# A hybrid decoder layer on eight cores: down-projection with the gated tokens stationary and whole rows of w_down streamed, and the last norm row by row

## The chip, the cores and the metric

The kernel runs on the 8 cores of one Trainium2 chip, as one program on every core. Time is device time in microseconds (us) of the slowest core, and lower is better. Engines are called PE (TensorE, matmuls; PEld are its weight loads), DVE (VectorE), ACT (ScalarE), POOL (GpSimd) and SP (SyncE, which here issues the DMAs). PSUM is the memory of 8 banks of 128 x 512 words into which PE writes, and out of which DVE and ACT read.

## The reference

One decoder layer over 2048 tokens of width 1024, cut to what the change touches (D_MODEL 1024, D_FF 2816):

```python
def conv_gated_ffn(h, w_up, conv_w, conv_b, w_down):
    z = h @ w_up                                  # (S, 2*D_FF)
    zp = jnp.pad(z, ((0, 0), (CONV_WIDTH - 1, 0), (0, 0)))
    zc = conv_b
    for k in range(CONV_WIDTH):
        zc = zc + zp[:, k:k + S] * conv_w[k]
    g, u = jnp.split(zc, 2, axis=-1)
    return (jax.nn.silu(g) * u) @ w_down

# per layer, after the input projection and the three head groups gave y (S, 1024):
y = rmsnorm(y.reshape(B, S, 16, 64), mix_norm_g)  # per head
x = x + y @ w_o
x = x + conv_gated_ffn(rmsnorm(x, norm2_g), w_up, conv_w, conv_b, w_down)
return rmsnorm(x, final_g)
```

## The kernel before

Each core owns two blocks of 128 tokens (256 tokens, `OWN`), and with the two halo tokens ahead of each block 260 (`TOK`). Up to the attention's end it streams keys and values of all tokens; that part takes some 330 us and is not changed. Everything after it is held transposed: partitions are 128 columns of the model width (8 chunks, `KD`) or of the feed-forward width (22 chunks, `NF`), and tokens lie along the free dimension.

Every fp32 product of the projections is made of three fp32r matmuls. Both factors are split into a high part, which ACT writes by a rounding copy (`wd_hi`, `up_hi`, `g_hi`), and a low part, which DVE or POOL writes as the difference (`wd_lo`, `up_lo`, `g_lo`). `split_products` (L211) issues high x high, high x low and low x high; its lines 214 to 216 are all that the profile shows of such a product, so that one tells them apart by tile names. A matmul is named out<-moving,stationary.

The stages after the attention are:

- heads: squares of y per head (`y_sq`), 16 small matmuls a group of heads (`sum_heads`, L2026), mean on DVE, inverse root by `pow` on POOL (`inverse_heads`, L892 and L893: two own blocks and the halo in three instructions), spread by DVE copies, transposed back by PE (`turn_heads`, L2047), then the output projection with w_o.
- up: 44 products `up(i)` of 24 matmuls with 260 moving tokens each, i even for the gate and odd for the other half of chunk i // 2. Raw weights come in by 512 KB, go through ACT, and are split by DVE for the i in `DVE_UP` and by POOL else. The second norm is applied late: `up(0)` and `up(1)` run on unnormed tokens, then the sum of squares, `pow` on POOL (L978, L979), a spread on DVE (L1707, L1708), and a transpose on PE (L2172) give `rstd2`, by which DVE scales every `up(i)` in its bank. `up(i)` uses one of six banks (z, turned, proj, two each), in turns.
- down: for each of 8 output chunks `dc` 66 matmuls with 128 x 128 of w_down stationary and the 256 gated tokens moving, into one of the two `turned` banks. Per chunk two loads of 704 KB, two high copies (L1281), two low parts (L1741), a residual add on DVE (L1762), a square (L1303) and a scaled copy (L1305) on ACT, and an add of squares on POOL (L963).
- last norm: two small sums over partitions on PE (L2140), mean (L1768), `pow` on POOL (L985), spread (L1770), transpose (L2194), four multiplies (L1775), four stores of 256 KB (L768).

The order on each engine is the order of the code, written out by hand; semaphores alone tie the engines together. SP issues its DMAs in code order too and waits for a buffer ahead of each.

## Time and profile before

| | |
|---|---|
| median of 2 runs | 586.79 us (586.78 to 586.80) |
| the profiled execution | 585.84 us |
| its span on the slowest core (core 5) | 584.0 us |
| spans of the other cores | 577.5 to 583.5 us |
| PE busy | 566.8 us, 97% |
| DVE, ACT, POOL busy | 394.8, 316.1, 296.0 us |
| mean granted clock, core 5 | 0.936 (cores 0 and 1: 0.960) |

The span is the time from the first to the last instruction of a core; 1.84 us of the execution lie around it. All rows are of core 5. The granted clock is the share of TensorE's full clock of 2.4 GHz that it was given. In its stages, up runs from about 369 to 511.6 us, down from 511.6 to 575.2 us, and the last norm from there to the end.

### The profile page before, as it was taken

The numbers are of one execution on the slowest core, as the hardware profiler recorded it, in microseconds if no ns is written. First come the engines' busy times: TensorE is split into PE (matmuls) and PEld (weight loads), VectorE is DVE, ScalarE is ACT, GpSimd is POOL, SyncE is SP. The second block draws the span as 40 slices with busy tenths as digits, with TensorE's granted clock in tenths as the row PEclk, the third lists the DMA queues.
The fourth block names the chain that finished last, engine by engine and source line by source line (L and its number), as shares of the span: only waits on it lengthen the run. The fifth ranks groups of instructions, "written<-read, shape, count | busy, mean of one in ns | idle before, by whom it ended". The sixth has DMA issues, their size and how long they took to land.

```text
span 584.0 us, 11151 instructions; the slowest of 8 cores (577.5 to 584.0 us)
## 1 busy us (share of the span) xinstructions
PE 566.8 (97%) x4140; PEld 539.9 (92%) x4140; DVE 394.8 (68%) x678; ACT 316.1 (54%) x594; POOL 296.0 (51%) x319
## 2 busy tenths in 40 slices
PE   7999999999999999999999999999999999999995
PEld 6899998999999898999988789989999999999994
DVE  2979869795757797576679867666566665564342
ACT  5776485544545465654458545456565656444430
POOL 4633577341515374664635765639777777401110
PEclk8998899999999999999999889888888888999998
DMA  8986945252525344140314237527765555035601
GB/s 214 330 254 177 216 128 146 89 141 77 116 88 113 100 109 109 39 107 2 74 37 147 73 109 219 200 55 262 238 222 195 180 167 185 1 102 197 199 1 72
DMA packets 34740, 80.18 MB, mean 137 GB/s; under 512 B 6528, under 2 KB 15104, under 8 KB 34560
## 3 DMA queue, kind: packets, MB, share of 16 engines
q1 hardware_dynamic: 34688, 79.49, 45.7%
q8 instruction: 33, 0.54, 0.4%
q14 instruction: 19, 0.16, 0.1%
HBM read 68.45 MB, written 1.05 MB: 119 GB/s over the span
## 4 chain that ended last, share of the span: by engine, by line
PE 80%; issue 7%; POOL 4%; DVE 4%; ACT 2%; DMA 2%; SPq 1%; POOLq 0%; DVEq 0%
PE proj L214 12%; PE proj L216 12%; PE proj L215 12%; PE turned L214 7%; PE turned L215 7%; PE turned L216 7%; PE z L214 4%; PE z L215 4%; PE z L216 4%; PE z L1863 3%; PE turned L1884 3%; POOL gate L844 2%; DMA w_raw<-in_w_first 2%; PE y_acc L1903 1%; PE y_acc L1900 1%
## 5 line engine op out<-in xcount | busy, mean ns | idle before, releaser
L967 POOL TENSOR_TENSOR up_lo<-up_raw,up_hi 128x1024 fp32r<-128x1024 f32 x28 | 67.3, 2411 | 27.5 <-ACT up_hi L1238 27.2
L214 PE MATMUL proj<-x_hi,wk_hi 128*128 128x256 f32 x256 | 74.7, 292 | 0.7 <-DVE wk_lo L1323 0.7
L215 PE MATMUL proj<-x_lo,wk_hi 128*128 128x256 f32 x256 | 72.7, 284 | 0.0
L216 PE MATMUL proj<-x_hi,wk_lo 128*128 128x256 f32 x256 | 72.7, 284 | 0.0
L838 POOL COPY carry<-keep 128x2 f32<-128x2 f32 (+1 forms) x56 | 10.5, 188 | 96.1 <-DVE keep L1399 52.7
L214 PE MATMUL proj<-wv_hi,x_hi 128*128 128x512 f32 x128 | 52.6, 411 | 0.0
L216 PE MATMUL proj<-wv_hi,x_lo 128*128 128x512 f32 x128 | 50.6, 395 | 0.0
L214 PEld LDWEIGHTS proj<-x_hi,wk_hi 128*128 128x128 f32 x256 | 49.4, 193 | 1.1 <-DVE wk_lo L1323 0.8
L215 PE MATMUL proj<-wv_lo,x_hi 128*128 128x512 f32 x128 | 50.3, 393 | 0.0
L215 PE MATMUL turned<-g_lo,wd_hi 128*128 128x256 f32 x176 | 50.0, 284 | 0.0
L216 PE MATMUL turned<-g_hi,wd_lo 128*128 128x256 f32 x176 | 50.0, 284 | 0.0
L214 PE MATMUL turned<-g_hi,wd_hi 128*128 128x256 f32 x176 | 50.0, 284 | 0.0
L215 PEld LDWEIGHTS proj<-x_lo,wk_hi 128*128 128x128 f32 x256 | 49.4, 193 | 0.0
L216 PEld LDWEIGHTS proj<-x_hi,wk_lo 128*128 128x128 f32 x256 | 49.4, 193 | 0.0
L794 POOL TENSOR_TENSOR x_lo<-x_raw,x_hi 128x512 fp32r<-128x512 f32 x30 | 38.7, 1294 | 20.1 <-ACT x_hi L1019 20.1
L1418 DVE TENSOR_TENSOR att<-turned,att 128x512 fp32r<-128x512 f32 x48 | 32.3, 673 | 13.8 <-ACT att L1091 13.8
L844 POOL TENSOR_TENSOR gate<-keep,gate 128x512 f32<-128x512 f32 (+1 forms) x36 | 41.1, 1140 | 0.0
L1080 ACT ACTIVATE gate<-z 128x512 f32<-128x512 f32 (+1 forms) x36 | 20.6, 572 | 36.2 <-PE z L1863 33.9
L214 PE MATMUL z<-x_hi,up_hi 128*128 128x260 f32 x128 | 38.3, 299 | 0.0
L216 PE MATMUL z<-x_hi,up_lo 128*128 128x260 f32 x128 | 38.1, 298 | 0.0
L215 PE MATMUL z<-x_lo,up_hi 128*128 128x260 f32 x128 | 38.1, 298 | 0.0
L1741 DVE TENSOR_TENSOR wd_lo<-wd_raw,wd_hi 128x1408 fp32r<-128x1408 f32 x16 | 27.4, 1750 | 12.9 <-ACT wd_hi L1281 12.9
(322 smaller groups left out, 1962.9 us busy)
## 6 DMA issues: line engine op xcount, KB each, us to landing
up_raw<-in_w_up SPq DMA_DIRECT2D x30, 512.0 KB, 4.8
wd_raw<-in_w_down SPq DMA_DIRECT2D x16, 704.0 KB, 5.6
x_raw<-in_x_tiles SPq DMA_DIRECT2D x28, 256.0 KB, 3.5
x_tok<-in_x_tokens SPq DMA_DIRECT2D x14, 512.0 KB, 4.1
up_raw_more<-in_w_up SPq DMA_DIRECT2D x14, 512.0 KB, 4.5
w_raw<-in_w_first SPq DMA_DIRECT2D x11, 512.0 KB, 10.1
k_t<-k_hi SPq DMA_DIRECT2D x32, 128.0 KB, 2.4
k_t<-k_lo SPq DMA_DIRECT2D x32, 128.0 KB, 2.4
```

Source lines behind the costliest of these rows:

```text
L214: pe.matmul(out, sh, mh, start=first and i == 0, stop=False)
L215: pe.matmul(out, sh, ml, start=False, stop=False)
L216: mm = pe.matmul(out, sl, mh, start=False, stop=last and i == n - 1)
L794: pool.tensor_tensor(x_low(X)[:, ks, 0:w], x_raw(X, q), x_high(X)[:, ks, 0:w].bitcast(F32), ALU.subtract).then_inc(xlo_done, 1)
L838: pool.tensor_copy(carry_of(n), m["keep"][0:r, n % RING, 0:w, 0]).then_inc(carried, 1)
L844: pool.tensor_tensor(g, m["keep"][0:r, n % RING, 0:w, 1:TW + 1], g, ALU.mult).then_inc(weighted, 1)
L967: pool.tensor_tensor(m["up_lo"][:, i % 4], up_raw(i).rearrange("p (k f) -> p k f", k=KD), m["up_hi"][:, i % 4].bitcast(F32), ALU.subtract) ...
L1080: act.activation(m["gate"][0:r, n % RING, 0:w], zz, ACT.Sigmoid).then_inc(gate_done, 1)
L1418: dve.tensor_tensor(att_columns(r, 1, own), turned[r % 2][:].rearrange("p (c t) -> p c t", t=P), att_columns(r, 0, own).bitcast(F32), ALU. ...
L1741: dve.tensor_tensor(m[f"wd_lo{dc % 2}"][:, fs], m["wd_raw"][:, dc % 2].rearrange("p (f d) -> p f d", f=NF)[:, fs], m[f"wd_hi{dc % 2}"][:, ...
L1863: mm = pe.matmul(out, m["q_t"][:, h, a, own], k_t[T % 2][:, h], start=a == 0, stop=a == 1)
L1884: mm = pe.transpose(bank[:, (2 * c + x) * P:(2 * c + x + 1) * P], gate[:, x, keys], ident[:])
```

## The change

The down-projection is turned around. The stationary operand is now 128 gated tokens of one chunk (`g_hi`, `g_lo`), and the moving operand half a row block of w_down, 128 x 512. The output has tokens on partitions, and four banks (`y_acc`, `misc`, both `turned`) hold two token blocks by two halves of the width. All 22 chunks `f` are accumulated in them, so that a row block of w_down (128 x 1024, 512 KB) is loaded, split and used once. The residual gets into the banks first, by 16 transposes on PE (`turn_residual`). The last four rows (`LAST_ROWS`) are done for block 0 first, then for block 1.

The last norm is then a sum along the free dimension: ACT squares a bank with an accumulator (`square_out`), DVE adds the two halves and the epsilon (`mean_out`), POOL takes the power of one column, DVE multiplies the bank by it and by the broadcast gain `g_bc` (`finish`), and SP stores, for each block apart. `g_bc` is loaded during the attention. Beside it:

- three raw buffers of one row each (`WD_RAWS`), ten homes of split rows (`WD_SLOTS`); a home is written again when its row has been used (`rows_used`).
- up: DVE also splits the weights of `up(5)`, ahead of the spread of the second norm, `up(3)` runs ahead of the transposes of that norm, and ACT makes the high part of `up(6)` ahead of `rstd2`.
- heads: the halo of both blocks is one block of 4 rows (`HEAD_ROWS`), squares are written by two ACT instructions, one `pow` of 128 x 12 replaces three, 12 small sums a group replace 16, 3 transposes a chunk of heads replace 4.

```diff
-DVE_UP = (0, 2, 4)
+DVE_UP = (0, 2, 4, 5)
...
+DW = 512
+WD_SLOTS = 10
+WD_RAWS = 3
+LAST_ROWS = 4
...
+HEAD_ROWS = [P] * NBLK + [NHALO]
...
-            def load_down(dc, part):
-                if dc >= 2:
-                    sp.wait_ge(wd_split, 2 * (dc - 2) + part + 1)
-                cs = slice(part * NF // 2 * P, (part + 1) * NF // 2 * P)
-                sp.dma_start(m["wd_raw"][:, dc % 2, cs], io["w_down"][dc][:, cs]).then_inc(wd_loaded[2 * (dc % 2) + part], 16)
+            def load_down(p):
+                if p >= WD_RAWS:
+                    sp.wait_ge(wd_split, p - WD_RAWS + 1)
+                sp.dma_start(m["wd_raw"][:, p % WD_RAWS], io["w_down"][p]).then_inc(wd_loaded[p % WD_RAWS], 16)
...
-                for b in range(BPT):
-                    pool.tensor_tensor(m["y_stat"][:, 1, b, cols], m["y_stat"][:, 0, b, cols], m["minus_half"][:, 0:w], ALU.pow).then_inc(head_pow, 1)
-                pool.tensor_tensor(m["y_stat_halo"][:, 1, :, cols], m["y_stat_halo"][:, 0, :, cols], m["minus_half"][0:HALO, 0:NBLK * w].rearrange("p (b c) -> p b c", b=NBLK), ALU.pow).then_inc(head_pow, 1)
+                pool.tensor_tensor(m["y_stat"][:, 1, :, cols], m["y_stat"][:, 0, :, cols], m["minus_half"][:, 0:3 * w].rearrange("p (b c) -> p b c", b=NBLK + 1), ALU.pow).then_inc(head_pow, 1)
...
+            def high_d(p):
+                act.wait_ge(wd_loaded[p % WD_RAWS], 16 * (p // WD_RAWS + 1))
+                if p == 4:
+                    act.wait_ge(wu_split_dve, len(DVE_UP))
+                    act.wait_ge(wu_split_pool, len(POOL_UP))
+                if p == 6:
+                    act.wait_ge(up_done, 2 * NF)
+                if p >= WD_SLOTS:
+                    act.wait_ge(rows_used, p - WD_SLOTS + 1)
+                act.activation(wd_home(p, 0), m["wd_raw"][:, p % WD_RAWS], ACT.Copy).then_inc(wd_high, 1)
+
+            def square_out(half, b):
+                act.wait_ge(down_done, 2 * b + half + 1)
+                act.activation(m["y_out"][:, b, half * DW:(half + 1) * DW], down_bank(half, b)[:], ACT.Square, scale=D ** -0.5,
+                               accum_out=m["x3_stat"][:, half, b:b + 1]).then_inc(x3_squared, 1)
...
             dve.tensor_scalar(m["x2_stat_halo"][:, 0], misc[0:HALO, 68:72:2], 1.0 / D, EPS, ALU.mult, ALU.add).then_inc(mean2_done, 2)
+            low_up(5)
             dve.wait_ge(pow2_done, 2)
...
+            def mean_out(b):
+                dve.wait_ge(x3_squared, 2 * b + 2)
+                dve.tensor_scalar(m["x3_stat"][:, 3, b:b + 1], m["x3_stat"][:, 0, b:b + 1], m["x3_stat"][:, 1, b:b + 1], EPS, ALU.add, ALU.add).then_inc(mean3_done, 1)
+
+            def finish(b):
+                if b == 0:
+                    dve.wait_ge(gf_loaded, 16)
+                dve.wait_ge(pow3_done, b + 1)
+                for half in range(2):
+                    cols = slice(half * DW, (half + 1) * DW)
+                    dve.scalar_tensor_tensor(out=m["y_out"][:, b, cols], in0=down_bank(half, b)[:], scalar=m["x3_stat"][:, 4, b:b + 1], in1=m["g_bc"][:, cols],
+                                             op0=ALU.mult, op1=ALU.mult).then_inc(out_ready, 1)
...
+            def turn_residual(half, b):
+                for q in range(4):
+                    pe.matmul(down_bank(half, b)[:, q * P:(q + 1) * P], own_block(m["x2"][:, 4 * half + q], b), ident[:],
+                              is_transpose=True, start=q == 0, stop=False)
+
+            def down(f, blocks):
+                pe.wait_ge(wd_split, f + 1)
+                pe.wait_ge(g_split, f + 1)
+                for b in blocks:
+                    tokens = slice(b * P, (b + 1) * P)
+                    for half in range(2):
+                        cols = slice(half * DW, (half + 1) * DW)
+                        mm = split_products(pe, down_bank(half, b)[:], [(m["g_hi"][:, f, tokens], m["g_lo"][:, f, tokens], wd_home(f, 0)[:, cols], wd_home(f, 1)[:, cols])],
+                                            first=False, last=f == NF - 1)
+                        if f == NF - 1:
+                            mm.then_inc(down_done, 1)
+                return mm
...
+            for f in range(NF - LAST_ROWS):
+                mm = down(f, (0, 1))
+                if f < NF - WD_SLOTS:
+                    mm.then_inc(rows_used, 1)
+            for b in range(NBLK):
+                for f in range(NF - LAST_ROWS, NF):
+                    down(f, (b,))
```

How the order changes at three places follows, each before and after.

PE at the end of up and the start of down, before (z is the bank of `up(43)`):

```order
L215 MATMUL z<-x_lo,up_hi 128x260
L216 MATMUL z<-x_hi,up_lo 128x260
L214 MATMUL turned<-g_hi,wd_hi 128x256 [waits wd_split,g_split,conv_done]
L215 MATMUL turned<-g_lo,wd_hi 128x256
L216 MATMUL turned<-g_hi,wd_lo 128x256
```

The same place now:

```order
L220 MATMUL z<-x_lo,up_hi 128x260
L221 MATMUL z<-x_hi,up_lo 128x260
L2191 MATMUL turned<-ident,x 128x128 [waits conv_done,g_split]
L2191 MATMUL turned<-ident,x 128x128 x7
L219 MATMUL y_acc<-wd_hi_a,g_hi 128x512 [waits g_split,wd_split]
L220 MATMUL y_acc<-wd_lo_a,g_hi 128x512
L221 MATMUL y_acc<-wd_hi_a,g_lo 128x512
L219 MATMUL turned<-wd_hi_a,g_hi 128x512
```

Eight transposes of the residual stand ahead of the first product, moving and stationary have changed places, and the bank changes every three matmuls. The other eight transposes stand between `up(4)` and `up(5)`.

DVE at the end of down and in the last norm, before:

```order
L1741 TENSOR_TENSOR wd_lo<-wd_raw,wd_hi 128x1408 [waits wd_high] x2
L1762 TENSOR_TENSOR x<-turned,x 128x2x128 [waits down_done] x2
L1768 TENSOR_SCALAR x_stat<-misc 128x2 [waits x3_summed]
L1770 COPY x_spread<-x_stat 128x256 [waits pow3_done]
L1775 TENSOR_TENSOR y_out<-y_out,y_acc 128x512 [waits x3_scaled,bc3_done]
L1775 TENSOR_TENSOR y_out<-y_out,y_acc 128x512 x3
```

The same place now (wd_lo_a is one of the three regions with homes of split rows):

```order
L1761 TENSOR_TENSOR wd_lo_a<-wd_raw,wd_hi_a 128x1024 [waits wd_high] x2
L1766 TENSOR_SCALAR x_stat<-x_stat 128x1 [waits x3_squared]
L1775 SCALAR_TENSOR_TENSOR y_out<-y_acc,x_stat,g_bc 128x512 [waits pow3_done,gf_loaded]
L1775 SCALAR_TENSOR_TENSOR y_out<-turned,x_stat,g_bc 128x512
L1766 TENSOR_SCALAR x_stat<-x_stat 128x1 [waits x3_squared]
L1775 SCALAR_TENSOR_TENSOR y_out<-misc,x_stat,g_bc 128x512 [waits pow3_done]
L1775 SCALAR_TENSOR_TENSOR y_out<-turned,x_stat,g_bc 128x512
```

The residual adds are gone from DVE, and so are the spread and PE's transpose; the block that ends last has one tiny instruction and two of 128 x 512.

DVE in the second norm, at the start of up, before:

```order
L1674 TENSOR_TENSOR up_lo<-up_raw_more,up_hi 128x1024 [waits wu_high]
L1704 TENSOR_SCALAR x_stat<-misc 128x2 [waits x2_summed]
L1705 TENSOR_SCALAR x_stat_halo<-misc 2x2
L1707 COPY x_spread<-x_stat 128x256 [waits pow2_done]
L1708 COPY x_spread_halo<-x_stat_halo 2x256
```

The same place now:

```order
L1727 TENSOR_SCALAR x_stat<-misc 128x2 [waits x2_summed]
L1728 TENSOR_SCALAR x_stat_halo<-misc 2x2
L1697 TENSOR_TENSOR up_lo<-up_raw_more,up_hi 128x1024 [waits wu_high]
L1731 COPY x_spread<-x_stat 128x256 [waits pow2_done]
L1732 COPY x_spread_halo<-x_stat_halo 2x256
```

The low part of `up(5)` has come over from POOL and stands between the mean and the spread.

PE at the same place, before (the bank turned is that of `up(2)` and of `up(3)`):

```order
L216 MATMUL turned<-x_hi,up_lo 128x260
L2172 MATMUL y_acc<-ident,x_spread 128x128 [waits spread2_done]
L2172 MATMUL y_acc<-ident,x_spread 128x128
L2172 MATMUL y_acc<-ident,x_spread_halo 128x2 x2
L214 MATMUL turned<-x_hi,up_hi 128x260 [waits x2_done,wu_split_pool]
```

Now (proj is the bank of `up(4)`):

```order
L221 MATMUL turned<-x_hi,up_lo 128x260
L2215 MATMUL y_acc<-ident,x_spread 128x128 [waits spread2_done]
L2215 MATMUL y_acc<-ident,x_spread 128x128
L2215 MATMUL y_acc<-ident,x_spread_halo 128x2 x2
L219 MATMUL proj<-x_hi,up_hi 128x260 [waits y_normed,wu_split_dve]
```

The transposes stand one `up(i)` later.

## Rows read from the trace of the kernel before

**Rows 1.** Windows; columns: PE, PEld, DVE, ACT, POOL busy, clock, DMA share, GB/s

```profile
100.00:120.00 20.00, 20.00 (x147) 18.84 (x146) 15.78 (x25) 8.69 (x20) 7.96 (x11) 1.00 0.37 109
...
391.70:500.00 108.30, 108.30 (x817) 108.29 (x817) 66.71 (x143) 65.66 (x107) 84.77 (x36) 0.82 0.59 196
500.00:511.60 11.60, 11.60 (x98) 11.60 (x98) 7.15 (x16) 5.63 (x10) 4.21 (x2) 0.99 0.00 0
511.60:575.20 63.60, 63.60 (x531) 63.60 (x530) 27.27 (x26) 23.51 (x30) 4.82 (x7) 0.98 0.34 115
```

**Rows 2.** Timeline around down, all engines; columns: start us, us, instruction, idle before

```profile
511.62 0.28 PE L214 MATMUL turned<-g_hi,wd_hi 128*128 128x256 f32 x1
...
515.22 3.15 DVE L1741 TENSOR_TENSOR wd_lo<-wd_raw,wd_hi 128x1408 fp32r<-128x1408 f32 x2
...
575.07 0.28 PE L216 MATMUL turned<-g_hi,wd_lo 128*128 128x256 f32 x1
```

**Rows 3.** Timeline of PE, single matmuls of 512 and of 260 columns

```profile
103.96 0.39 PE L216 MATMUL proj<-wv_hi,x_lo 128*128 128x512 f32 x1
...
105.80 0.39 PE L215 MATMUL proj<-wv_lo,x_hi 128*128 128x512 f32 x1
...
496.06 0.30 PE L214 MATMUL turned<-x_hi,up_hi 128*128 128x260 f32 x1
...
499.26 0.30 PE L214 MATMUL turned<-x_hi,up_hi 128*128 128x260 f32 x1
```

**Rows 4.** Timeline of the last norm, all engines

```profile
575.39 0.42 DVE L1762 TENSOR_TENSOR x<-turned,x 128x256 f32<-128x256 f32 x1 [7.49 <-PE turned L216]
...
576.96 0.16 DVE L1768 TENSOR_SCALAR x_stat<-misc 128x2 f32<-128x2 f32 x1 [1.15 <-PE misc L2140]
577.20 0.72 POOL L985 TENSOR_TENSOR x_stat<-x_stat,minus_half 128x2 f32<-128x2 f32 x1 [8.03 <-DVE x_stat L1768]
...
578.78 2.48 DVE L1775 TENSOR_TENSOR y_out<-y_out,y_acc 128x512 f32<-128x512 f32 x4 [0.53 <-PE y_acc L2194]
```

**Rows 5.** Groups of instructions by line and shape; columns: busy us, mean ns

```profile
L1091 ACT ACTIVATE att<-turned 128x512 fp32r<-128x512 f32 x48 | 28.2, 588 | 0.0
L1741 DVE TENSOR_TENSOR wd_lo<-wd_raw,wd_hi 128x1408 fp32r<-128x1408 f32 x16 | 27.4, 1750 | 12.9 <-ACT wd_hi L1281 12.9
L1281 ACT ACTIVATE wd_hi<-wd_raw 128x1408 fp32r<-128x1408 f32 x16 | 21.3, 1367 | 0.0
L1370 DVE SCALAR_TENSOR_TENSOR v_t<-proj,rcol,v_t 128x512 fp32r<-128x512 f32 x16 | 11.8, 737 | 13.3 <-ACT v_t L1059 13.3
...
L1029 ACT ACTIVATION_READ_ACCUMULATOR x_tok<-x_tok 128x1 f32 x14 | 2.7, 190 | 0.0
```

**Rows 6.** Timeline of the heads, PE and then POOL

```profile
319.43 0.60 PE L1884 MATMUL turned<-ident,gate 128*128 128x128 f32 x4
319.87 1.38 PE L2026 MATMUL misc<-head_sel,y_sq 128*128 128x2 f32 x16
...
327.21 2.38 POOL L892 TENSOR_TENSOR y_stat<-y_stat,minus_half 128x4 f32<-128x4 f32 x2
...
331.16 1.97 POOL L892 TENSOR_TENSOR y_stat<-y_stat,minus_half 128x4 f32<-128x4 f32 x2
```

**Rows 7.** Timeline of the second norm and the first gated chunk

```profile
378.01 2.46 DVE L1707 COPY x_spread<-x_stat 128x256 f32<-128x256 f32 x1 [1.49 <-POOL x_stat_halo L979]
...
380.72 0.44 PE L2172 MATMUL y_acc<-ident,x_spread 128*128 128x128 f32 x2 [1.47 <-DVE x_spread_halo L1708]
...
388.90 0.41 DVE L1733 TENSOR_TENSOR g_lo<-z,g_hi 128x256 fp32r<-128x256 f32 x1
...
389.25 7.23 POOL L967 TENSOR_TENSOR up_lo<-up_raw,up_hi 128x1024 fp32r<-128x1024 f32 x3 [8.93 <-ACT up_hi L1238]
```

**Rows 8.** The page's DMA issues; columns: count, KB each, median us to landing

```profile
wd_raw<-in_w_down SPq DMA_DIRECT2D x16, 704.0 KB, 5.6
...
w_raw<-in_w_first SPq DMA_DIRECT2D x11, 512.0 KB, 10.1
```

More of the change, by code:

```diff
@@ L365, in memory @@
     assert last <= y_sb0
-    t, _ = lay(nc, b0, [("wd_hi1", [P, NF, P], F32R), ("wd_lo1", [P, NF, P], F32R), ("y_out", [P, KD, OWN], F32)])
+    t, last = lay(nc, b0, [("wd_hi_b", [P, 2, 2 * DW], F32R), ("wd_lo_b", [P, 2, 2 * DW], F32R)])
+    m.update(t)
+    assert last <= starts(b0, up)[1]
+    t, last = lay(nc, starts(b0, up)[1], [("wd_hi_c", [P, 4, 2 * DW], F32R), ("wd_lo_c", [P, 4, 2 * DW], F32R)])
+    m.update(t)
+    assert last <= gate0
+    t, _ = lay(nc, pre["w_raw_more"], [("g_bc", [P, D], F32), ("y_out", [P, NBLK, D], F32)])
     m.update(t)
@@ L759, in _ @@
                 if i in (12, 18, 24, 30):
-                    n = i // 6 - 2
-                    load_down(n // 2, n % 2)
-            for dc in range(2, KD):
-                load_down(dc, 0)
-                load_down(dc, 1)
-            for half in range(4):
-                cs = slice(2 * half, 2 * half + 2)
-                sp.wait_ge(out_done, half + 1)
-                sp.dma_start(io["out"][:, cs], m["y_out"][:, cs]).then_inc(out_stored, 16)
-            sp.wait_ge(out_stored, 64)
+                    load_down(i // 6 - 2)
+            for p in range(4, NF):
+                load_down(p)
+            sp.wait_ge(out_ready, 2)
+            sp.dma_start(io["out"][0], m["y_out"][:, 0]).then_inc(out_stored, 16)
+            sp.wait_ge(out_ready, 3)
+            sp.dma_start(io["out"][1][:, 0:DW], m["y_out"][:, 1, 0:DW]).then_inc(out_stored, 16)
+            sp.wait_ge(out_ready, 4)
+            sp.dma_start(io["out"][1][:, DW:D], m["y_out"][:, 1, DW:D]).then_inc(out_stored, 16)
+            sp.wait_ge(out_stored, 48)
         @block.gpsimd
@@ L981, in _ @@
                 low_up(i)
-            for dc in range(KD - 1):
-                sum_squares(dc, x3_squared, x3_summed, slice(0, OWN))
-            pool.wait_ge(mean3_done, 1)
-            pool.tensor_tensor(m["x3_stat"][:, 1, 0:2], m["x3_stat"][:, 0, 0:2], m["minus_half"][:, 0:2], ALU.pow).then_inc(pow3_done, 1)
+            for b in range(NBLK):
+                pool.wait_ge(mean3_done, b + 1)
+                pool.tensor_tensor(m["x3_stat"][:, 4, b:b + 1], m["x3_stat"][:, 3, b:b + 1], m["minus_half"][:, 0:1], ALU.pow).then_inc(pow3_done, 1)
         @block.scalar
@@ L1249, in _ @@
                     high_up(dc - 3)
-            for i in range(2, 6):
+            for i in range(2, 7):
                 high_up(i)
@@ L2044, in turn_heads @@
                         pe.wait_ge(y_normed, 5)
-                    for b, w in enumerate(BLOCK_ROWS):
-                        src = m["head_spread"][:, b, cs] if b < NBLK else m["head_spread_halo"][:, b - NBLK, cs]
-                        mm = pe.transpose(own_block(bank[:, 0:TOK], b), src.rearrange("t h e -> t (h e)"), ident[0:w, 0:w])
+                    for b, w in enumerate(HEAD_ROWS):
+                        src = m["head_spread"][0:w, b, cs]
+                        out = own_block(bank[:, 0:TOK], b) if b < NBLK else two(bank[:, 0:TOK])[:, :, 0:HALO]
+                        mm = pe.transpose(out, src.rearrange("t h e -> t (h e)"), ident[0:w, 0:w])
                     mm.then_inc(head_bc, 1)
@@ L2164, in up @@
                 mm.then_inc(up_done, 1)
+            def turn_residual(half, b):
[7 more added lines that the diff above has]
+                    tokens = slice(b * P, (b + 1) * P)
+                    for half in range(2):
+                        cols = slice(half * DW, (half + 1) * DW)
[4 more added lines that the diff above has]
+                return mm
             up(0)
@@ L2169, in _ @@
             up(2)
+            up(3)
             pe.wait_ge(spread2_done, 2)
```

175 lines of the change are left out of this document (76 added, 99 removed).

## The prediction

> **What bounds the kernel now.** I read the clock and busy times by stage first, then the starts of single matmuls, then the timeline of the end, then the two places ahead of down where the change moves work. The stages show PE busy in the whole of up and down, with DVE, ACT and POOL well below it [rows 1]. Down is 528 matmuls of 256 moving columns, from 511.62 to the start of the last at 575.07: 63.45 / 527 = 0.1204 us each, without a hole [rows 2]. So inside down only fewer or faster PE instructions help. Behind the last matmul everything is one chain: from 575.19 (575.07 + 0.12) to the end of the span at 584.0 it takes 8.81 us, and PE does almost nothing in it. The granted clock is the other thing to see: 0.82 in up until 500, 0.99 in its last 11.6 us, 0.98 in down, 1.00 in the attention [rows 1].
>
> **Down itself.** 22 rows x 2 blocks x 2 halves x 3 = 264 matmuls of 512 columns take the place of 528 of 256. The columns are the same, so only the cost per instruction goes. The nearest rows are the 512-column products of the attention, at full clock too: eight intervals from 103.96 to 105.80, 0.230 us each [rows 3]. 264 x 0.230 = 60.7 us against 63.57: **-2.85 us**. Those matmuls also have a fresh stationary operand each and fp32r factors, as here; unlike here they stay in one bank, and no row shows what a change of bank every three matmuls costs. I take nothing for it and keep +1 us for the range.
> The Trainium skill (TensorE: Matmul & The Clock Gate, Part 1) gives 215.7 ns from start to start for 512 columns on a warm array. This trace differs, 230 ns, and the sum goes by the trace; by the page the stage would be 57.0 us.
>
> **The residual.** Four transposes of 128 x 128 in the attention start at 319.43, and the next work starts at 319.87: 0.11 us each [rows 6]. The eight ahead of down cost **+0.9 us** on PE; the other eight fall between up(4) and up(5), where PE will wait anyway (below). The eight adds on DVE that go were off the path.
>
> **Do the rows come in time?** Rows 0 to 3 are split during up, rows 4 to 6 lie raw at its end. DVE reaches them after the last g_lo, as it now reaches its first L1741 at 515.22 [rows 2]. One row costs DVE 3.15 / 2 x 1024 / 1408 = 1.15 us and ACT 1.37 x 1024 / 1408 = 1.0 us [rows 2, 5]; row 4 is split at 516.4. A raw buffer then goes round in landing + ACT + DVE + some 0.3 of handing over: with 5.6 us, the landing of 704 KB [rows 8], that is 8.05 us for three rows, 2.7 a row, and PE wants 12 x 0.230 = 2.76 a row. Row 7 is ready at 524.5, wanted at 531.8; row 21 (after 4.67 more rounds, in steps of three: row 19 at 556.7, row 21 at 559.0), wanted at 566.3 because block 0 goes through the last four rows first. No wait, with 7 us to spare at both ends. In that sum ACT and DVE are 36 to 42% busy. Homes are no limit: row 10 needs row 0 used, at 515.3.
>
> **The last norm.** Block 0 is finished under the 24 matmuls (5.5 us) of block 1's last rows. For block 1, from the last matmul's end as now (575.39): ACT square of 512 columns out of PSUM 0.59, accumulator 0.19 [rows 5], DVE add 0.16 with 0.1 of hand-over, POOL pow 0.72 with 0.1, both as now [rows 4], DVE two multiplies of 0.74 [rows 5], the second overlapping to 0.70, with 0.05 ahead. Sum 3.35 us, to 578.74, against 578.78 + 2.48 = 581.26 now [rows 4]. What follows is the store of 256 KB in either kernel, 2.74 us. That gives **-2.5 us**. A pow of one column instead of two may be shorter, the accumulator on PSUM dearer: -2.0 to -3.2.
>
> **Heads.** Three pows a group take 327.21 to 331.16, 3.95 us [rows 6]. One of 12 columns I put at 2.4 (two columns take 0.72, four 1.19, so some 0.12 to 0.24 a column). PE has attention work of its own until about then, so this alone gives little: from here PE's own list counts. Four fewer small sums in each of the last two groups at 1.38 / 16 = 0.085 [rows 6] make 0.7, eight tiny transposes less some 0.8 at the same price of an instruction, and ACT's second square (0.2) is hidden. **-1.5 us**, between 0 and -2.5.
>
> **The start of up.** DVE's spread takes 2.46 us at 378.01, because POOL works beside it, and PE waits 1.47 us for it at 380.72 [rows 7]. That wait goes: DVE splits up(5) under POOL's pow, the spread finds POOL idle, and PE has up(3) ahead of the transposes. What is late next? rstd2 then comes 1.3 us later than now (24 x 0.120 = 2.9 for up(3), less 1.6 no longer waited), and with it the whole DVE and ACT chain up to the first g_lo, 388.90 + 0.41 = 389.31 now [rows 7], 390.6 then. up(6) needs that g_lo for its bank, and PE, which has run up(4), eight transposes and up(5), is there at 389.2 and waits 1.4 us. up(7) needs its low part from POOL. Now POOL ends those of up(6) and up(7) at 389.25 + 2.41 = 391.66 and 394.07 [rows 7], and PE, released by the first, starts up(7) 24 x 0.133 = 3.2 us on, at 394.9. Then ACT's high copy for up(7) comes behind the chain, 1.3 us later, and POOL, idle until it, ends at 395.2. So the wait is moved, not saved: **+0.4 us**, with the eight transposes inside it. Its bounds: -1.5 (the old wait gone and nothing new) to +2.0 (two waits in place of one, and PE at a low clock after each). From up(8) on PE is the bound again at 0.133 us a matmul, (499.26 - 496.06) / 24 [rows 3].
> DVE's four low parts of rows (4 x 1.15) instead of two (2 x 1.6) in up, and ACT's, lie under 66.7 and 65.7 busy us of 108.3 [rows 1]. The gain vector's load waits for weights long split; nothing is behind it that is late.
>
> **Sum.** -2.85 + 0.9 - 2.5 - 1.5 + 0.4 = -5.55 us, off the profiled execution's 585.84: 580.3. The runs' median stands 0.95 above it, so I forecast **581.2 us**, -1.0%. A measurement of this kernel tells about 2% (11.7 us) from no change, so this counts as the same.
>
> **Rivals.**
> Clock in down (the one on the slow side). The granted clock is 0.82 while all engines and the DMAs work in up, and near 1 in down [rows 1]. Down gets denser now. If it falls to up's level, a 512-column matmul costs 0.230 x 0.133 / 0.120 = 0.255 us, 264 of them 67.4, +6.7 on the forecast: **587.9 us**, slower than before. The break-even is at an interval of (60.7 + 5.55) / 264 = 0.251 us. For it: PE's density. Against: POOL is idle in down, the attention runs 512 columns at 1.00 with more of DVE and POOL beside it, and weight loads are halved. Chance 0.12.
> The Trainium skill (the same page, Part 1, on the peak-current limiter) says that once three cores of a die run dense matmuls the die is held at 13/16 of the clock, depending on the data. The 0.82 of up agrees; down before, 0.98 with all eight cores in it, does not, and that is why this has no more than its 0.12.
> Rows come late. If a row of 512 KB lands in 10.1 us, as the first weights do [rows 8], a round is 12.6 us, row 21 is ready at 516.4 + 2.3 + 5 x 12.6 = 581.7 and PE ends some 15 us late: **596 us**. The break-even is a landing of about 8.2 us. Against: 704 KB loads, two at a time, landed in 5.6. Chance 0.05.
> Faster streaming. From 256 to 512 columns a matmul goes from 0.1204 to 0.230 us, 0.219 for 512 further columns [rows 2, 3]; if the fixed 0.011 of an instruction hid here as it does not there, 264 x 0.219 = 57.8 us, 2.9 below the forecast: **578.3 us**. The attention's rows speak against it. Chance 0.07.
> The change gains only at the end: the start of up costs its +2.0, the bank changes +1, the heads give 0, the tail only 2.0; then -2.85 + 0.9 - 2.0 + 2.0 + 1.0 = -0.95 from the median, **585.8 us**. Chance 0.08.
>
> **How the numbers follow.** The forecast's own case (579 to 584) has 0.68. From 577 to 588 the range takes in the streaming rival, the gain at the end alone and the clock's fall to its price, and leaves out the late rows and the outer parts of the others, some 0.15. Faster than 575.1 would need two of the bounds below at once: 0.03. Slower than 598.5 needs late rows and a low clock: 0.03. The rest, 0.94, is within 2%.
>
> **What would show it.** Down: 264 matmuls with 0.230 between starts, granted clock 0.97 or more; no wait of PE for wd_lo. Tail: under 6.5 us from the last matmul to the span's end. Up: PE waits twice, at up(6) for g_lo and at up(7) for up_lo, 1 to 2 us each. Heads: PE starts the output projection 1 to 2 us earlier. A clock near 0.82 in down, or PE waiting for wd_lo, would make the forecast wrong, and so would a gain in up.

## The result, and the profile after

The changed kernel takes 582.0 us (median of 14 runs) against 587.06 us for the kernel before (11 runs): a ratio of 0.9888, 95% interval 0.9855 to 0.9920, which is within 2% and still clear of 1. The prediction was 581.2 us. Its profiled execution has a span of 579.9 us on its slowest core (core 7), against 584.0. Ratios leave out runs in which part of the chip had a lower clock than the rest; medians of single kernels take in all runs.

All rows of after in this section are of core 7 unless said otherwise. First the stages, by windows with the columns of [rows 1]:

```profile
100.00:120.00 20.00, 20.00 (x147) 18.84 (x145) 15.21 (x25) 8.86 (x20) 7.95 (x11) 1.00 0.33 100
400.00:500.00 100.00, 100.00 (x753) 100.00 (x752) 64.85 (x132) 61.32 (x101) 77.02 (x33) 0.81 0.57 184
500.00:509.80 9.80, 9.80 (x82) 9.80 (x82) 5.96 (x14) 3.90 (x8) 2.84 (x2) 0.97 0.00 0
510.60:530.00 19.40, 19.40 (x83) 15.83 (x82) 11.36 (x12) 9.23 (x11) 0.00 (x0) 0.93 0.50 165
530.00:550.00 20.00, 20.00 (x83) 16.54 (x82) 11.03 (x9) 9.73 (x10) 0.00 (x0) 0.89 0.68 235
550.00:573.60 23.60, 23.60 (x105) 19.23 (x103) 2.85 (x4) 1.78 (x6) 0.56 (x1) 1.00 0.05 22
```

Up has the same low clock as before. What is new stands in the three windows of down: PE is busy throughout, but its clock is 0.93, then 0.89, and 1.00 only in the last 23.6 us, where [rows 1] have 0.98 for the whole stage. These are means of two values, as narrower windows of the same core show:

```profile
524.00:532.00 8.00, 8.00 (x33) 6.62 (x32) 3.95 (x4) 3.19 (x3) 0.00 (x0) 0.81 0.74 261
533.00:539.00 6.00, 6.00 (x28) 4.97 (x27) 3.68 (x3) 2.76 (x3) 0.00 (x0) 1.00 0.71 207
```

The clock is 0.81 from 523.0 to 532.3 and from 539.1 to 548.1, 18.3 us in all. The kernel before has the same level in its down, from 547.7 to 555.6, 7.9 us on core 5:

```profile
548.00:555.00 7.00, 7.00 (x55) 7.00 (x54) 2.42 (x3) 3.16 (x4) 0.73 (x1) 0.81 0.62 206
```

Core 2 of the same execution had the full clock in down:

```profile
510.00:530.00 20.00, 20.00 (x89) 16.46 (x88) 10.50 (x9) 9.41 (x10) 0.00 (x0) 1.00 0.77 239
530.00:550.00 20.00, 20.00 (x88) 16.25 (x88) 7.88 (x7) 6.26 (x6) 0.00 (x0) 1.00 0.40 124
```

88 matmuls in 20 us where core 7 has 83. The timeline of PE around down (core 7) shows the new form:

```profile
509.81 1.04 PE L2191 MATMUL turned<-ident,x 128*128 128x128 f32 x8
510.60 0.48 PE L219 MATMUL y_acc<-wd_hi_a,g_hi 128*128 128x512 f32 x1
...
573.54 0.40 PE L221 MATMUL turned<-wd_hi_a,g_lo 128*128 128x512 f32 x1
```

From the first start to the last it is 62.94 us, against 63.45 in [rows 2]: 0.51 less. On core 2 the same distance is 60.65, and the low clock accounts for the rest: there a matmul starts every 0.263 us and not every 0.230, which on 18.3 us makes 2.3. In the kernel before, cores 0 to 3 have 1.00 throughout down and take 62.60. Eight transposes ahead of it cost 510.60 - 509.81 = 0.79 us.

The page's DMA issues:

```profile
wd_raw<-in_w_down SPq DMA_DIRECT2D x22, 512.0 KB, 4.6
```

A row lands in 4.6 us (median) where the prediction reckoned 5.6. The waits of PE from 330 us to the end are these two (us in total, times, longest), so none is for a row of w_down:

```profile
PE z L219 <- POOL up_lo L987: 1.4, 1, 1.4
PE z L219 <- DVE g_lo L1757: 1.3, 1, 1.3
```

The timeline of all engines in the second norm and the first gated chunks, beside [rows 7]:

```profile
376.78 0.29 DVE L1731 COPY x_spread<-x_stat 128x256 f32<-128x256 f32 x1 [1.27 <-POOL x_stat_halo L999]
...
387.93 0.41 DVE L1757 TENSOR_TENSOR g_lo<-z,g_hi 128x256 fp32r<-128x256 f32 x1
...
388.50 0.36 PE L219 MATMUL z<-x_hi,up_hi 128*128 128x260 f32 x1 [1.28 <-DVE g_lo L1757]
...
390.63 7.24 POOL L987 TENSOR_TENSOR up_lo<-up_raw,up_hi 128x1024 fp32r<-128x1024 f32 x3 [9.91 <-ACT up_hi L1260]
...
393.05 0.39 PE L219 MATMUL z<-x_hi,up_hi 128*128 128x260 f32 x1 [1.45 <-POOL up_lo L987]
```

The spread takes 0.29 us with POOL idle where it took 2.46 beside POOL. The wait for it is gone, and two others stand in its place.

The end, the timeline of all engines beside [rows 4]:

```profile
573.97 0.60 ACT L1309 ACTIVATE y_out<-turned 128x512 f32<-128x512 f32 x1
574.47 0.20 ACT L1309 ACTIVATION_READ_ACCUMULATOR y_out<-turned 128x1 f32 x1
574.70 0.21 DVE L1766 TENSOR_SCALAR x_stat<-x_stat 128x1 f32<-128x1 f32 x1 [3.20 <-ACT y_out L1309]
574.99 0.55 POOL L1004 TENSOR_TENSOR x_stat<-x_stat,minus_half 128x1 f32<-128x1 f32 x1 [5.01 <-DVE x_stat L1766]
575.58 0.75 DVE L1775 SCALAR_TENSOR_TENSOR y_out<-misc,x_stat,g_bc 128x512 f32<-128x512 f32 x1 [0.67 <-POOL x_stat L1004]
576.24 0.74 DVE L1775 SCALAR_TENSOR_TENSOR y_out<-turned,x_stat,g_bc 128x512 f32<-128x512 f32 x1
```

Every step follows the one before without a gap of note. From the last matmul's start to the end of the span it is 579.9 - 573.54 = 6.36 us, against 584.0 - 575.07 = 8.93 in [rows 2].

Between the two slowest cores (before core 5, after core 7) the 4.1 us between the spans divide as follows, from the starts of PE's first matmul in each stage:

| stretch | before | after | difference |
|---|---|---|---|
| up to the first product of the output projection | 338.94 | 338.78 | -0.16 |
| output projection to up | 29.44 | 27.53 | -1.91 |
| up | 143.24 | 143.50 | +0.26 |
| residual ahead of down | 0 | 0.79 | +0.79 |
| down, first to last start | 63.45 | 62.94 | -0.51 |
| last start to the end | 8.93 | 6.36 | -2.57 |

The change leaves the instructions of the second row alone. What differs is the clock: windows over the first 16 us give core 5 one of 0.89 before and core 7 one of 1.00 after, and core 1 of the changed kernel, in the same execution, has 0.78 and takes 30.62 us. In the kernel before, three of eight cores take 29.2 to 29.4 us here and the others 27.6 to 28.1. Whether the shorter heads make the long stretch rarer is not shown. The first row hides 0.42 us: core 7 began the heads later than core 5.

### The profile page after: what moved, and what is told of

It is laid out like the page before. It is cut to its first block, busy times and chain, and to the rows that moved or that the text cites. A ratio compares the mean times of both kernels' runs of the same rounds, so it can differ in the third digit from the quotient of the medians.

```text
span 579.9 us, 10579 instructions; the slowest of 8 cores (569.3 to 579.9 us)
## 1 busy us (share of the span) xinstructions
PE 562.8 (97%) x3858; PEld 525.4 (91%) x3858; DVE 390.1 (67%) x669; ACT 314.8 (54%) x596; POOL 284.4 (49%) x305
## 4 chain that ended last, share of the span: by engine, by line
PE 83%; DVE 5%; issue 5%; ACT 3%; POOL 2%; DMA 1%; SPq 0%; DVEq 0%; POOLq 0%; ACTq 0%
PE proj L219 12%; PE proj L221 12%; PE proj L220 12%; PE turned L219 6%; PE turned L220 6%; PE turned L221 6%; PE z L219 5%; PE z L221 4%; PE z L220 4%; PE z L1884 3%; PE turned L1905 3%; PE y_acc L1924 2%; PE y_acc L1921 1%; POOL gate L863 1%; DMA w_raw<-in_w_first 1%
## 5 line engine op out<-in xcount | busy, mean ns | idle before, releaser
L987 POOL TENSOR_TENSOR up_lo<-up_raw,up_hi 128x1024 fp32r<-128x1024 f32 x28 | 66.9, 2394 | 29.2 <-ACT up_hi L1260 28.9
L1468 DVE TENSOR_TENSOR y_sb<-y_sb,y_acc 128x260 f32<-128x260 f32 x56 | 23.3, 416 | 16.2 <-PE y_acc L1924 13.5
L219 PE MATMUL proj<-x_hi,up_hi 128*128 128x260 f32 x112 | 33.6, 300 | 0.0
L987 POOL TENSOR_TENSOR up_lo<-up_raw_more,up_hi 128x1024 fp32r<-128x1024 f32 x12 | 29.5, 2463 | 8.1 <-ACT up_hi L1260 8.0
```

What stands on the lines that cost most here:

```text
L219: pe.matmul(out, sh, mh, start=first and i == 0, stop=False)
L987: pool.tensor_tensor(m["up_lo"][:, i % 4], up_raw(i).rearrange("p (k f) -> p k f", k=KD), m["up_hi"][:, i % 4].bitcast(F32), ALU.subtract) ...
L1468: dve.tensor_tensor(y_h, y_h, y_acc[:, 0:TOK], ALU.add).then_inc(y_added, 1)
```

## Experiments

Two executions can differ by more in one stage than the whole change is worth, so every experiment was read by stage on each core. The chip of the result above is called the first chip; its number is not on record. The first four experiments ran on a second chip, where the kernel before takes 574.39 us and the cores had a mean clock of 0.98 to 1.00 in most runs and no 0.81 in up in any profile.

**The old start of up.** The rest of the change stays, and ACT makes the high part of `up(6)` behind `rstd2` again:

```diff
-DVE_UP = (0, 2, 4, 5)
+DVE_UP = (0, 2, 4)
...
-            low_up(5)
             dve.wait_ge(pow2_done, 2)
...
-            up(3)
             pe.wait_ge(spread2_done, 2)
```

> The changed kernel with the start of up put back: POOL splits the weights of up(5), the second norm's transposes stand right behind up(2), the high part of up(6) comes behind rstd2. The residual's eight transposes stay between up(4) and up(5). Theory of the prediction (the wait was moved, not saved): up takes 0 to 1 us more or less than the 143.5 us of the changed kernel on the cores of die 1, the 1.5 us wait for the spread is back, the waits of 1.3 and 1.4 us at up(6) and up(7) are gone or under 0.5; time 581.5 to 583.5. Rival (the new order did save something): up 145 or more, time over 584.

Measured: 569.49 us, ratio to the kernel before 0.9899 (0.9858 to 0.9940). Up takes 132.5 to 133.4 us, the changed kernel at the same clock (below) 133.0 on most cores. PE waits 1.7 to 1.9 us for the spread, and on five cores 0.6 for up_lo as well, instead of 1.4 and 1.3. So the new start of up is worth nothing: a wait was moved.

**The norm first.** DVE still splits `up(5)`, but the norm's transposes go back behind `up(2)`, and ACT makes the high parts of `up(6)` and `up(7)` after the first two chunks' taps:

```diff
-            for i in range(2, 7):
+            for i in range(2, 6):
                 high_up(i)
...
-            up(3)
             pe.wait_ge(spread2_done, 2)
...
-            for i in range(4, 2 * NF):
+            for i in range(3, 2 * NF):
...
+                if i < 2:
+                    high_up(i + 6)
-                if 7 <= i + 4 < 2 * NF:
+                if 8 <= i + 4 < 2 * NF:
```

> The changed kernel with DVE still splitting up(5), but the second norm's transposes right behind up(2) again, and ACT making the high parts of up(6) and up(7) in its idle time behind the first two taps. Theory (the waits at up(6) and up(7) come from the norm being applied 2.9 us late and from ACT's order): the spread is ready when up(2) ends, no wait over 0.3 us is left in up, up takes 140.8 us where it took 143.5, time 2.7 us less, 579. Rival (the chain of DVE and ACT bounds up(6) to up(8) whatever the order): waits of the same length turn up one or two products later, time unchanged at 582.

Measured: 567.66 us, ratio 0.9881 (0.9854 to 0.9907). Up takes 130.3 to 130.6 us on six cores, 131.5 and 131.8 on two. PE's one wait that all eight cores share (core 7):

```profile
PE y_acc L2216 <- DVE x_spread_halo L1734: 0.6, 1, 0.6
```

That is 2.4 us off up. The early split still leaves POOL idle for the spread, and the waits for g_lo and up_lo are gone; which part of that is the norm's place and which ACT's order was not tried apart. It was run twice more.

> The transposes of the second norm right behind up(2), the low part of up(5) on DVE as in the changed kernel. In its first run PE waited 0.6 us at the transposes and nowhere behind them, against 1.4 and 1.3 us in the changed kernel, and up took 130.6 us against 133.0. So beside the changed kernel on the same chip: 2.4 us less from the first to the last matmul of up, and 2 to 2.5 us less in all. The rival, that the two chips or runs differed and not the kernels: up of the same length as in the changed kernel.

Measured on a fourth chip: up 130.56 to 131.00 us on all eight cores, against 133.00 to 133.84 on the six cores of the changed kernel beside it that had the full clock there. The stage is settled. The total was not: 581.45 us, with pairs of cores at a low clock in nearly every run of all kernels on that chip.

> The same kernel once more, in more rounds: norm transposes right behind up(2), DVE splits up(5). Its up stage is 2.4 us shorter than the changed kernel's at the same clock, but the total of its first run did not show that (ratio 0.9881 to the kernel before, the changed kernel's own is 0.9878 to 0.9888). If the 2.4 us come through to the slowest core, the ratio is 0.9885 - 2.4/574 = 0.984; if the slowest core is set by what varies between cores ahead of up (the attention's end, the half clock at the heads), it stays at 0.987 to 0.989.

Measured on a fifth chip: 568.83 us, ratio 0.9856 (0.9821 to 0.9891), between the two expectations. The interval holds the changed kernel's 0.9888 as well. In the total the gain over it is not shown, in the stage it is.

**The heads alone**, put into the kernel before: the halo as one block of 4 rows, one `pow` of 12 columns, 12 small sums, 3 transposes a chunk.

```diff
+HEAD_ROWS = [P] * NBLK + [NHALO]
...
-        ("y_stat", [P, 2, 2, 16], F32), ("y_stat_halo", [HALO, 2, NBLK, 16], F32),
+        ("y_stat", [P, 2, NBLK + 1, 16], F32),
```

> The kernel before with the heads' part of the change alone: halo as one block of four rows, one pow a group, 12 small sums and 3 transposes. Theory of the prediction (fewer PE instructions, 1.5 us): time 585.5, every core reaches its output projection 1 to 2 us earlier counted from its last scores. Rival (what counts is the clock: with the shorter wait some cores run the eight joins at full clock, 3.8 us from the first transpose to the output projection, others at half of it, 6.6 us): the stretch is one of these two values on each core, the time varies from run to run by some 3 us, its median 583 to 586.

Measured: 571.51 us, ratio 0.9953 (0.9938 to 0.9967), 2.7 us less (1.9 to 3.6). Most of the gain is not the count of instructions. From the first `head_spread` transpose to the output projection it is 3.82 us on five cores, 5.41 on one and 6.48 and 6.28 on two. The changed kernel shows the same two kinds of core in one execution. Core 5, timeline of PE:

```profile
331.84 1.05 PE L2069 MATMUL z<-ident,head_spread 128*128 128x128 f32 x6
332.82 2.02 PE L2034 MATMUL proj<-y_sb,comb 128*128 128x260 f32 x8
...
335.66 0.39 PE L219 MATMUL z<-y_hi,wo_hi 128*128 128x260 f32 x1
```

Core 7, the same instructions:

```profile
332.29 1.64 PE L2069 MATMUL z<-ident,head_spread 128*128 128x128 f32 x6
333.85 3.83 PE L2034 MATMUL proj<-y_sb,comb 128*128 128x260 f32 x8
...
338.78 0.39 PE L219 MATMUL z<-y_hi,wo_hi 128*128 128x260 f32 x1
```

Their clocks over the same stretch, by windows with the columns of [rows 1], first core 5:

```profile
332.00:335.00 3.00, 3.00 (x18) 2.20 (x15) 2.96 (x9) 2.06 (x4) 2.31 (x2) 1.00 0.02 5
```

And core 7:

```profile
332.00:335.00 3.00, 3.00 (x12) 2.11 (x11) 2.03 (x8) 1.06 (x1) 1.97 (x2) 0.50 0.03 11
```

The second is 1.2 GHz. Ahead of it PE had idled on both cores (2.86 and 2.87 us busy of the four from 326 on). In the kernel before all eight cores take 5.75 to 7.09 us here, core 5 with a clock of 0.50 from 332 to 335.

What the instructions alone are worth shows where the clock is the same. The stretch to compare runs from the first small sum to the output projection. The kernel before, core 5, starts the sum at 319.87 [rows 6] and the output projection here:

```profile
338.94 0.39 PE L214 MATMUL z<-y_hi,wo_hi 128*128 128x260 f32 x1
```

The heads alone, core 4, which fell to the half clock too:

```profile
318.55 1.29 PE L2032 MATMUL misc<-head_sel,y_sq 128*128 128x2 f32 x12
...
337.05 0.39 PE L215 MATMUL z<-y_hi,wo_hi 128*128 128x260 f32 x1
```

And core 5 of it, which kept the full clock:

```profile
318.40 1.29 PE L2032 MATMUL misc<-head_sel,y_sq 128*128 128x2 f32 x12
...
333.87 0.39 PE L215 MATMUL z<-y_hi,wo_hi 128*128 128x260 f32 x1
```

That is 19.07 us before, 18.50 at the same clock and 15.47 at the full one. So the shorter heads let many cores, not all, keep their clock, and a core that loses it gains some 0.6 us. What the slowest core gained on this chip is not shown in full: two of the three slowest cores of the profile (569.5 and 569.4 us) had the half clock, and no trace of the kernel before was taken there.

**Six homes instead of ten** of split rows, to hold loads and splits closer to their use:

```diff
-WD_SLOTS = 10
+WD_SLOTS = 6
```

> The changed kernel with 6 homes of split rows instead of 10, so that loads and splits are paced by PE over the whole of down instead of ending 20 us ahead of it. Theory A (the granted clock of 0.85 to 0.93 in the first 35 us of down comes from the other engines and DMAs working in a burst beside PE): clock in down 0.97 or more on die 1, the 264 matmuls in 61.5 us or less instead of 62.9, time 580.5. Theory B (it comes from any work beside PE, or from PE's own density): the lower clock lasts longer, as the work beside it does, and down takes 63 to 64.5 us.

Measured: 570.23 us, ratio 0.9930 (0.9905 to 0.9955). Down takes 61.13 us on every core against 60.65: 0.48 dearer. The chip granted the full clock, so this told nothing of the clock. PE waits for nothing in down. The difference is where the homes lie: a row in one of the first four homes (`wd_hi_a`, `wd_lo_a`) takes PE 2.80 us from its first matmul to the next row's, a row in the others 2.72 (core 4 of this kernel and of the changed one; the first row after a change of region takes up to 0.04 more). With ten homes 10 of the 22 rows lie in the first four, with six homes 16: 6 x 0.08 = 0.48. Why rows there take longer is not shown; the run without the stream has the same two values, so it is not the writing of rows beside PE.

The next four ran on a third chip, on which the kernel before takes 575.04 us.

**The changed kernel again**, unedited, as the reference.

> The changed kernel itself, unedited, as the reference for the three runs beside it. In the first profile the last matmul's start came 62.9 us after the first on cores 4 to 7 (clock 0.94 in the first half of the stage), 60.65 us on cores 2 and 3 (clock 1.00). If the clock theory holds, a chip that grants 1.00 in down shows 60.65 us on all cores, and one that grants less shows longer down stages exactly on those cores whose granted clock is lower while rows are loaded and split. If something else made down long on cores 4 to 7 (the rows' arrival, a bank), the long stages would stay on cores with a full clock.

Measured: 567.99 us, ratio 0.9878 (0.9841 to 0.9916). Down is 60.65 us on all eight cores, up 132.99 to 134.88, the tail (from the last matmul's start to the end) 5.98 to 6.42. With the full clock the prediction's rate holds on every core as a mean over the stage.

**256 columns.** Each product is issued as two of half the columns, in the same bank:

```diff
-                    for half in range(2):
-                        cols = slice(half * DW, (half + 1) * DW)
+                    for quarter in range(4):
+                        half, at = quarter // 2, quarter % 2 * 256
+                        cols = slice(half * DW + at, half * DW + at + 256)
```

> Each product of 128 x 512 is issued as two of 128 x 256 into the two halves of the bank: 528 matmuls as in the kernel before, orientation, homes and tail as in the changed kernel. The theory that down's gain is the fixed cost per instruction: a start to start of 0.1204 us, 528 x 0.1204 = 63.6 us less one, down 2.8 us longer than in the changed kernel at the same clock, the total 2 to 3 us above it. The rival, that it is something in the new orientation (fewer stalls, stationary tokens), gives down as in the changed kernel, 60.65 us, and the same total.

Measured: down takes 63.29 to 63.30 us on every core, 2.65 more than with 512 columns. The ratio of the whole to the kernel before, 1.0151 (1.0095 to 1.0207), overstates it: in each of its runs two pairs of cores or one had a low clock for a long stretch (cores 2 and 3, and 6 and 7, ran at 0.81 from 20 to 160 us of the profiled execution); on the cores without that the spans are 565.3 to 567.5. The stage bears out the theory of the fixed cost and not the rival, that the orientation itself is faster. The kernel before, at full clock (in the run of the heads alone), has 62.60 us for its 528 matmuls, so the new orientation with 256 columns is 0.7 slower; only the width pays, 60.65.

**Without the stream.** The kernel leaves out the loads and splits of the rows 10 to 21 and uses the rows 0 to 9 in their place, so its output is another sum; ACT and DVE stop at the same row:

```diff
-            for p in range(4, NF):
+            for p in range(4, WD_SLOTS):
                 load_down(p)
...
-                pe.wait_ge(wd_split, f + 1)
+                pe.wait_ge(wd_split, min(f + 1, WD_SLOTS))
```

> Leaves work out: only the first ten rows of w_down are loaded and split, and PE uses them again for the rows 10 to 21 (so the output is another sum), with the same 264 matmuls. The theory that the clock is lowered by what the other engines and the transfers do beside PE expects a granted clock of 1.00 and 60.65 us from first to last start of down on every core, 2.2 us less than the changed kernel where that one's clock is 0.93. The rival, that PE's own denser matmuls lower it, expects the same low clock and the same 62.9 us. On a chip that grants the full clock to both, the two can't be told apart, and down is 60.65 us in both; a shorter down than that would mean that PE waited for rows after all.

Measured: 568.69 us, ratio 0.9870 (0.9805 to 0.9935), down 60.65 us on every core. Full clock in both, so the clock's cause stays untold, but PE never waited for a row.

**No rows kept for the end:**

```diff
-LAST_ROWS = 4
+LAST_ROWS = 0
```

> No rows are kept for the end: every row is done for block 0 and then block 1. Block 0's four banks end 1.4 us (6 matmuls) ahead of block 1's and not 5.5 us, so its squares, power and multiplies come into the tail. The prediction's sum for a block is square, accumulator, mean, power, two multiplies of 0.74: on DVE block 0's two multiplies (1.5 us) now stand ahead of block 1's mean unless that comes first, and the store of block 0 ahead of block 1's. I expect 0.5 to 1.5 us more from the last matmul to the end, 1.1 by the queue on DVE. The rival, that the last chain is set by ACT and POOL alone, expects no difference in the tail.

Measured: the tail is 6.89 to 7.22 us against 5.98 to 6.42, by the means of eight cores 7.04 against 6.24, 0.80 more. In the timeline of its core 7 block 1's mean stands behind block 0's second multiply:

```profile
558.47 0.74 DVE L1775 SCALAR_TENSOR_TENSOR y_out<-turned,x_stat,g_bc 128x512 f32<-128x512 f32 x1
559.13 0.20 DVE L1766 TENSOR_SCALAR x_stat<-x_stat 128x1 f32<-128x1 f32 x1
```

ACT's accumulator was read at 558.02 + 0.20, so the mean waited 0.9 us for DVE. The queue on DVE is the cause: the rival expected no difference. Of the total, three of four runs had a pair of cores at a low clock (median 583.28 us, lowest 570.55), and it says nothing here.

**The stream again, on the fourth chip.** There the kernel before ran between 573.28 and 613.99 us, and nearly all runs of every kernel had pairs of cores at a low clock; the comparison is by stage.

> The changed kernel once more, on another chip if one comes, as the reference for the two runs beside it. If the chip grants a low clock in up as in the first profiles (0.82), I expect down at 62 to 63 us on the cores whose clock falls while rows are loaded and split, and 60.65 on the others; if it grants the full clock, 60.65 on all.

Measured (585.17 us): in the profiled execution (581.76 us) cores 2 to 7 take 60.65 us in down, cores 0 and 1 66.85 and 66.84.

> As before, leaves out the loads and splits of the rows 10 to 21 and uses the rows 0 to 9 in their place. On a chip that grants less than the full clock in down of the changed kernel, the theory that the loads and splits beside PE lower it expects 60.65 us on every core, the rival that PE's own density does expects the changed kernel's 62 to 63 us. On a chip with the full clock: 60.65 in both, nothing told.

Measured (596.09 us): in the profiled execution (587.51 us) all eight cores have the low clock, and down takes 66.7 to 67.6 us on each, without the loads and splits of the rows 10 to 21. Windows of core 3 in this kernel:

```profile
360.00:390.00 30.00, 28.16 (x235) 27.29 (x233) 18.36 (x31) 15.16 (x25) 14.62 (x10) 1.00 0.49 175
400.00:500.00 100.00, 100.00 (x752) 100.00 (x751) 64.91 (x132) 60.87 (x99) 77.04 (x33) 0.81 0.53 179
515.00:535.00 20.00, 20.00 (x78) 16.62 (x77) 4.74 (x4) 3.19 (x3) 0.00 (x0) 0.81 0.22 77
535.00:550.00 15.00, 15.00 (x59) 12.47 (x58) 0.00 (x0) 0.00 (x0) 0.00 (x0) 0.81 0.00 0
```

From 535 to 550 us no other engine works, no transfer runs, and the clock is still 0.81. Windows of core 3 of the changed kernel beside it, with all its loads and splits:

```profile
515.00:535.00 20.00, 20.00 (x89) 16.35 (x88) 10.33 (x10) 9.86 (x10) 0.00 (x0) 1.00 0.74 245
```

So loads and splits beside PE are neither needed for the low clock to last nor enough to bring it. My theory, formed on the first profile, where the clock came back just as the splits ended, falls for this chip. Nor does down's own form of matmul decide: the low clock begins in up, at 400.1 us on core 3, and ends at 559.4, while the same matmuls run on to 576.6. What lowers it, and why one pair of cores and not another in the same program, stays open. So does the cause of the 0.93 and 0.89 on the first chip, where no run without the stream was made. There, in one profile each, the changed kernel has more low clock in down than the kernel before (15.2 to 18.3 us on six cores against 7.9 to 9.8 on four); whether the change brings that is not shown.

## Why the prediction came out right, and where it was not

The time and the sign are right, 0.8 us off. Of the steps down was mis-sized, the heads had the wrong price and left out the clock, and a difference that no step had made up for both. Two of the prediction's own signs failed on the profiled core: the clock in down was not 0.97 or more, and the output projection did not start 1 to 2 us earlier.

- **Down, -2.85 us: mis-sized.** The new rate was right as a mean (264 x 0.230 = 60.7; measured 60.65 on every core with the full clock); by home it is 0.233 or 0.227. But I took it off 63.57 us, which [rows 1] show at a clock of 0.98, while the 0.230 came from rows at 1.00. At one clock the kernel before needs 62.60, and the term is -1.95. On the profiled slowest core the changed kernel had the low clock for 18.3 us of down and the kernel before for 7.9, and -0.51 remained.
- **The rival of the clock in down** thus came in part on the first chip. Its price was too low. It took the ratio 0.133 / 0.120 from narrower matmuls and put 0.255 us on one of 512 columns; at 0.81 the traces show 0.263 (133 starts between 515 and 550 us on core 0 of the changed kernel, fourth chip), which is 69.3 us for 264 and not 67.4. That the stage took 66.85 there is no confirmation: the clock was low for 50 us of it.
- **A change of bank, 0 us:** right to within what the runs show: the stage runs at the 0.230 of the rows that stay in one bank. No run has the new form in one bank.
- **The two rules of the Trainium skill.** The Trainium skill (TensorE: Matmul & The Clock Gate, Part 1) gives 215.7 ns for 512 columns; over the whole stage the trace at full clock shows 60.65 / 263 = 0.231 us, so the trace's own rate was the better choice (an estimate by the page's figure is 56.9 us for the stage, the prediction had 57.0). The rule of the Trainium skill on the same page, of a die held at 13/16 = 0.8125 while the load lasts, agrees with the level, 0.81 over 100 us. It does not agree with the place: on the fourth chip cores 0 and 1 had it with cores 2 and 3 of the same die at 1.00, all with the same dense matmuls. Nor does it agree with the end, since the clock of core 0 came back some 16 us before those matmuls were through.
- **The residual, +0.9:** 0.79 measured.
- **Rows in time:** right. PE waits for none; with 4.6 us to land instead of 5.6 there was more room than reckoned, and the run without the stream has the same 60.65.
- **The last norm, -2.5:** -2.57. ACT's square to the end of the second multiply is 576.98 - 573.97 = 3.0 us against 3.35, half of the difference by the `pow` of one column (0.55 and not 0.72); the store took 2.9 and not 2.74.
- **Heads, -1.5, from 0 to -2.5: the price was wrong and the clock left out.** At the half clock, which the kernel before has here, fewer instructions bring 0.6 us and not 1.5: 19.07 to 18.49 on the profiled cores, from the first small sum to the output projection. Four small sums less save 0.09 us a group (1.31 to 1.22, to the next matmul) and not 0.34. I counted at the price of the kernel before and didn't look at the clock of that stretch; where a core keeps it, 3.6 us are gone. The heads alone brought 2.7 us (1.9 to 3.6), at the edge of my range and for another reason. The one `pow` takes 2.26 us against my 2.4.
- **The start of up, +0.4:** both waits came where they were put, 1.3 for g_lo at `up(6)` and 1.4 for up_lo at `up(7)`, where the prediction had 1.4 for the first and 1 to 2 us for either. Up is +0.26 between the slowest cores. At full clock it is 133.0 against 132.5 to 133.4 with the old start.

The other rivals didn't come: no row was late, the stage did not stream faster than 0.230 us a matmul, and the gain was not at the end alone.

So the closeness is in part luck. On the profiled cores the terms made -2.19 us and not -5.55 (-0.16, -0.51, +0.79, +0.26, -2.57); 1.91 us of better clock between the output projection and up bring it to -4.10, and the rest of the gain in the medians, 587.06 to 582.0, is how the profiled executions lie beside them. On the third chip, with the full clock, the ratio of 0.9878 is 7.0 us, more than forecast. An estimate from the runs there and on the second chip: down -1.95, residual +0.79, heads -2.7, and -3.3 at the end, where the mean over the cores goes from 9.53 (heads alone) to 6.24. A median within 0.8 us of the forecast is therefore no proof of each term.

## What to carry to other kernels

A rate times a count is only to be taken off a stage whose clock is the same: read the clock of both rows, and correct first. Where PE idles shortly ahead of small dependent matmuls, shortening the chain may pay more than its instructions, since the core may keep its clock, and less on a core that doesn't. When a wait is removed by moving a producer earlier, follow the chain that now starts later; here the early split with the norm in its old place and ACT's order fitted to it took 2.4 us off the stage, and the early split with the norm one product later took nothing.

## What the runs showed of the hardware

- The low clock of 0.81 often comes to a pair of cores and not to a whole die. In the changed kernel's profile on the fourth chip cores 0 and 1 have 0.943 and 0.945 over the span and the other six 0.986 to 0.996; in the run with 256 columns it is cores 2 and 3 (0.945, 0.936) and 6 and 7 (0.942, 0.943). On the first chip all eight cores had it in parts of up. Windows of core 0 of the changed kernel, fourth chip:

```profile
400.00:500.00 100.00, 100.00 (x753) 100.00 (x752) 64.17 (x131) 59.48 (x97) 75.54 (x32) 0.81 0.56 174
...
535.00:550.00 15.00, 15.00 (x59) 12.48 (x58) 8.58 (x7) 6.56 (x7) 0.00 (x0) 0.81 0.53 176
556.00:572.00 16.00, 16.00 (x71) 13.09 (x70) 1.62 (x3) 1.38 (x4) 0.56 (x1) 0.98 0.00 0
```

 The clock is 0.81 from 398.5 to 557.5 us. This core takes 143.6 + 66.85 us in up and down where core 2 needs 133.0 + 60.65, 16.8 us less.
- What the low clock costs depends on the width. At 0.81 a matmul of 512 columns starts every 0.263 us against 0.230, 14% more; one of 260 columns in up every 0.133 against 0.120, 11% more (cores 0 and 2 of the same profile).
- Chips and executions differ: the same kernel before takes 587 us on the first chip and 574 to 576 on three others, and between 573 and 614 on the fourth.
- A copy of 128 x 256 on DVE took 2.46 us beside a working POOL and 0.29 us with POOL idle ([rows 7] and the row of 376.78 above).
- Twelve matmuls of 128 x 512 take 2.80 or 2.72 us, by the home in SBUF out of which they read their moving rows, at the same clock and with the same instructions (six homes instead of ten).
